# Gathers from the second tile's search on: an opening of eight takes, four more landing places, and per-set token rows

## The diff under test

The first set's numbers are spread over the partitions after chunk 9 (before: after chunk 13), and VectorE writes the gather indices just after the first operation of the second tile's search (before: after that search). Eight takes ("the opening") go through places 0, 4, 2 and 3, three of them inside the search's second half and five before the first `one_hots`; 28 instead of 32 takes lie between the spreads, in places 0, 1 and 4, the last ones in 0 and 1 alone. The token rows of sets 1 and 2 (`hrep`) are loaded separately, set 1's at gather 30 and set 2's at gather 40. The first four `weights` steps have a take each. 104 instead of 98 takes come before the `v` stage.

```diff
-S0_TAKES = 32
-S0_SLOTS = (0, 1, 4)
+NUMBERS_AT = 9
+OPENING = (0, 4, 2, 3, 0, 4, 2, 3)
+TAKES_IN_TOP = (2, 1)
+SPREAD_TAKES = 28
+S0_CYCLE, S0_LAST = (0, 1, 4), 6
+PAIRED = 8
 LATER_SLOTS = (0, 1, 2, 3)
-U_TAKES = (0, 0, 0, 1, 1, 4) + (7, 7, 7, 7, 7, 6, 6, 5, 4, 4)
-V_TAKES = N_TAKES - S0_TAKES - sum(U_TAKES)
+U_TAKES = (1, 1, 1, 1, 0, 4) + (7, 7, 7, 7, 7, 6, 6, 5, 4, 4)
+V_TAKES = N_TAKES - len(OPENING) - SPREAD_TAKES - sum(U_TAKES)
...
+        def slot_of(g):
+
+            if g < len(OPENING):
+                return OPENING[g]
+            if g < SET_G - S0_LAST:
+                return S0_CYCLE[(g - len(OPENING)) % len(S0_CYCLE)]
+            if g < SET_G + PAIRED:
+                return g % 2
+            return LATER_SLOTS[(g - SET_G - PAIRED) % len(LATER_SLOTS)]
...
+        ACT_OVER = {act_reaches(61.5): 7, act_reaches(69.5): 8}
...
+                if b in ACT_OVER:
+                    act.wait_ge(s_used, ACT_OVER[b])
...
+                if tt == 1:
+                    dve.wait_ge(s_rep, 1)
+                    for r_ in range(REP):
+                        rows = slice(r_ * SET_T, (r_ + 1) * SET_T)
+                        V.tensor_copy(gidx[rows], ps_rep[rows, :, 0, r_ * SET_G:(r_ + 1) * SET_G]).then_inc(s_gidx, 1)
                 top16([(gate[:, h], best_i[:, h].bitcast(U32), cand[:, h], cleft[:, h]) for h in range(PEER_H)])
...
                 for c in range(2):
+                    if tt == 1:
+                        for _ in range(TAKES_IN_TOP[c]):
+                            take(done)
+                            done += 1
...
+            while done < len(OPENING):
+                take(done)
+                done += 1
             dve.wait_ge(s_pkr, 2)
...
             for n in range(SPREADS):
                 one_hots(n)
-                while done < (n + 1) * S0_TAKES // SPREADS:
+                while done < len(OPENING) + (n + 1) * SPREAD_TAKES // SPREADS:
                     take(done)
                     done += 1
...
-                if g == S0_TAKES:
+                if g == SET_G - 2:
+                    pool.wait_ge(s_used, SET_G - S0_LAST)
+                    for r_ in range(REP):
+                        pool.dma_start(hrep[r_ * SET_T:(r_ + 1) * SET_T, 1], by_set[:, 1]).then_inc(s_hrep, 16)
+                if g == SET_G + PAIRED:
+                    pool.wait_ge(s_p0, HELD // BATCH)
                     pool.wait_ge(s_gmm, SPREADS)
-                    pool.wait_ge(s_used, S0_TAKES)
                     for r_ in range(REP):
-                        pool.dma_start(hrep[r_ * SET_T:(r_ + 1) * SET_T, 1:3], by_set[:, 1:3]).then_inc(s_hrep, 16)
+                        pool.dma_start(hrep[r_ * SET_T:(r_ + 1) * SET_T, 2], by_set[:, 2]).then_inc(s_hrep, 16)
                 if held is not None:
                     pool.wait_ge(s_used, held + 1)
-                elif g >= S0_TAKES:
-                    pool.wait_ge(s_p0, HELD // BATCH)
+                elif slot == 1:
+                    pool.wait_ge(s_pk, 2)
```

More of the change, by code:

```diff
@@ L333, in hybrid_block @@
         gathers, last_in = [], {}
+        def slot_of(g):
[6 more added lines that the diff above has]
+            return LATER_SLOTS[(g - SET_G - PAIRED) % len(LATER_SLOTS)]
         for g in range(N_TAKES):
-            slot = S0_SLOTS[g % len(S0_SLOTS)] if g < S0_TAKES else LATER_SLOTS[(g - S0_TAKES) % len(LATER_SLOTS)]
+            slot = slot_of(g)
             turn = sum(1 for other, _, _ in gathers if other == slot) + 1
@@ L347, in taken, with act_reaches @@
             return kind, s, g % SET_G
+        def act_reaches(kb):
+            return int((kb - 45.5) * 256) // N0
+        ACT_OVER = {act_reaches(61.5): 7, act_reaches(69.5): 8}
         def row_of(tensor, slot):
@@ L759, in _ @@
                 u_chunk((N_U + b) % 4, N_U + b, 0, N_U + b)
-                if b == EARLY - 7:
+                if b == NUMBERS_AT:
                     pe.wait_ge(s_hrow, 4)
-                    turn_picks(0)
                     pe.wait_ge(s_sel, 16)
@@ L765, in _ @@
                     for s_ in range(SETS):
-                        mm(ps_rep[:, s_, 0], sel_sb[:, s_], gidx_f[:], start=True, stop=True, skip_group_check=True)
+                        r = mm(ps_rep[:, s_, 0], sel_sb[:, s_], gidx_f[:], start=True, stop=True, skip_group_check=True)
+                    r.then_inc(s_rep, 1)
+                if b == EARLY - 7:
+                    turn_picks(0)
+                    pe.wait_ge(s_gidx, REP)
+                    for s_ in range(SETS):
                         r = mm(ps_rep[:, s_, 1], sel_sb[:, s_], pick_t[:, 0, 2].rearrange("p h k -> p (h k)"),
@@ L770, in _ @@
             turn_picks(1)
-            pe.wait_ge(s_gidx, REP)
             pe.wait_ge(s_grep, REP)
@@ L1092, in _ @@
                     picks_out(0)
-                    act.wait_ge(s_rep, 1)
+                    act.wait_ge(s_rep, 2)
                     for r_ in range(REP):
@@ L1447, in _, with take @@
             h_lower(h_hi)
+            def take(g):
+                kind, s_, k = taken(g)
+                slot, count, _ = gather_slot(g)
+                if kind == "u":
+                    if k == 0:
+                        dve.wait_ge(s_hrep, 64 * (s_ + 1))
+                    dve.wait_ge(s_gat[slot], count)
+                    V.scalar_tensor_tensor(gat[slot][:], gat[slot][:], 1.0, hrep[:, s_], ALU.mult, ALU.mult,
+                                           accum_out=dots[:, s_, k:k + 1]).then_inc(s_used, 1)
+                    return
+                if k == 0:
+                    dve.wait_ge(s_pact, s_ + 1)
+                    dve.wait_ge(s_used, g)
+                    own.did(V.tensor_tensor(pact[:, s_], pact[:, s_], gate_rep[:, s_], ALU.mult))
+                    own.did(V.memset(yacc[:, s_], 0.0)); own.settle()
+                dve.wait_ge(s_gat[slot], count)
+                if k:
+                    dve.wait_ge(s_used, g)
+                V.scalar_tensor_tensor(yacc[:, s_], gat[slot][:], pact[:, s_, k:k + 1], yacc[:, s_], ALU.mult,
+                                       ALU.add).then_inc(s_used, 1)
+            done = 0
             def top16(rows):
@@ L1507, in _ @@
                     own.did(V.tensor_reduce(pick_t[:, tt, c], e4, AX.X, ALU.add)); own.settle()
[L1508 to L1512, removed]
+                if tt == 0:
+                    first, second = (pick_t[:, 0, c].rearrange("p h k -> p (h k)") for c in range(2))
+                    V.scalar_tensor_tensor(gidx_f[:], first, float(NB), second, ALU.mult, ALU.add).then_inc(s_gidxf, 1)
                 dve.wait_ge(s_ge, tt + 1)
@@ L1517, in _ @@
                 V.tensor_tensor(gate, gate, tot.unsqueeze(2).to_broadcast(tri), ALU.mult).then_inc(s_pk, 1)
-                if tt == 0:
-                    first, second = (pick_t[:, 0, c].rearrange("p h k -> p (h k)") for c in range(2))
-                    V.scalar_tensor_tensor(gidx_f[:], first, float(NB), second, ALU.mult, ALU.add).then_inc(s_gidxf, 1)
+            while done < len(OPENING):
+                take(done)
+                done += 1
             dve.wait_ge(s_pkr, 2)
@@ L1537, in one_hots @@
                 r.then_inc(s_hot, 1)
[L1539 to L1559, removed]
             def weights(i):
@@ L1567, in _ @@
             dve.wait_ge(s_hrowd, 16)
-            done = 0
             for n in range(SPREADS):
                 one_hots(n)
-                while done < (n + 1) * S0_TAKES // SPREADS:
+                while done < len(OPENING) + (n + 1) * SPREAD_TAKES // SPREADS:
                     take(done)
```

## The program it belongs to

```python
v_top, i_top = lax.top_k(s, PEER_TOPK)
cand_s = (v_top[:, :, 0, :, None] + v_top[:, :, 1, None, :]).reshape(T, PEER_HEADS, -1)
...
best_s, best_pos = lax.top_k(cand_s, PEER_TOPK)
ids = jnp.take_along_axis(cand_i, best_pos, axis=-1)
g = jax.nn.softmax(best_s, axis=-1)
...
ub = jnp.take(u_tab, idb, axis=0)
act = jax.nn.gelu(jnp.einsum('tkd,td->tk', ub, xb).astype(jnp.float32))
vb = jnp.take(v_tab, idb, axis=0)
return jnp.einsum('tk,tkd->td', (gb * act).astype(xb.dtype), vb)
```

## Baseline

| what | value |
|---|---|
| time, median of 3 runs | 1849.15 us |
| span of the profiled execution | 1849.2 us |
| TensorE busy | 1746.1 us (94%) |
| VectorE busy | 1070.8 us (58%) |
| bytes moved by DMA | 672.99 MB, mean 364 GB/s |
| one `u` take, mean | 2288 ns |
| idle VectorE time before `v` takes, ended by a gather | 208.7 us |
| idle VectorE time before `u` takes, ended by a gather | 183.4 us |

### One profiled run, no edit

How to read it: one execution, slowest core, us unless ns; L and a number is a source line. 1 busy time by engine, 2 the same in 40 slices (tenths; PEclk the granted TensorE clock), 3 DMA queues, 4 the chain that set the end, 5 groups by cost and what they waited for, 6 DMA issues and landing times.

```text
span 1849.2 us, 26626 instructions
## 1 busy us (share of the span) xinstructions
PE 1746.1 (94%) x11476; PEld 1652.0 (89%) x11476; DVE 1070.8 (58%) x1396; ACT 265.0 (14%) x491; POOL 233.9 (13%) x211
## 2 busy tenths in 40 slices
PE   8999999998999999999999999999987988999996
PEld 6888888877999999999988899998887878899995
DVE  6668677797777978854445443444444545400545
ACT  2012311433631212210000000000000000000003
POOL 0000000000000022211222222222112222200210
PEclk9999999999999999999999999999999999999998
DMA  9999889886547699989999999999999999997991
GB/s 392 421 420 418 355 286 421 329 332 260 195 160 247 235 396 417 398 296 419 422 422 421 422 422 422 378 422 419 422 420 421 421 421 421 421 381 271 385 378 46
DMA packets 95517, 672.99 MB, mean 364 GB/s; under 512 B 12608, under 2 KB 13040, under 8 KB 14816
## 3 DMA queue, kind: packets, MB, share of 16 engines
q1 hardware_dynamic: 52368, 375.90, 50.5%
q0 software_dynamic: 29040, 208.50, 27.7%
q10 hardware_dynamic: 14016, 87.24, 12.2%
HBM read 665.41 MB, written 6.18 MB: 363 GB/s over the span
## 4 chain that ended last, share of the span: by engine, by line
PE 53%; DMA 34%; issue 4%; another core or an unknown queue 4%; DVE 4%; ACT 1%; SPq 0%; ACTq 0%; DVEq 0%
PE ps L522 33%; DMA wraw<-vtab 18%; DMA wraw<-wst 10%; PE ps L805 7%; DMA mod_first<-wmod 6%; PE ps L782 2%; PE ps L511 1%; PE ps L512 1%; PE ps L513 1%; PE ps L661 1%; PE ps L662 1%; PE ps L663 1%; DVE mod_first L1237 1%; DVE wlo L1397 0%
## 5 line engine op out<-in xcount | busy, mean ns | idle before, releaser
L522 PE MATMUL ps<-h,wraw 128*128 128x160 f32 (+1 forms) x4160 | 589.1, 301 | 20.4 <-ACT act_u L1076 9.5
L522 PEld LDWEIGHTS ps<-h,wraw 128*128 128x128 f32 x4160 | 571.0, 190 | 32.4 <-ACT act_u L1076 15.1
L1558 DVE SCALAR_TENSOR_TENSOR yacc<-gat,pact,yacc 128x2048 f32<-128x2048 f32 x96 | 225.6, 2350 | 210.1 <-DMA gat<-vtab,gidx 208.7
L1547 DVE SCALAR_TENSOR_TENSOR gat<-gat,hrep 128x2048 f32<-128x2048 f32 x96 | 219.6, 2288 | 183.5 <-DMA gat<-utab,gidx 183.4
L805 PE MATMUL ps<-p,vmore 128*128 128x160 f32 x2048 | 292.3, 303 | 22.9 <-DMA vmore<-vtab 22.9
L805 PEld LDWEIGHTS ps<-p,vmore 128*128 128x128 f32 x2048 | 283.6, 192 | 30.6 <-DMA vmore<-vtab 30.4
L805 PE MATMUL ps<-p,wraw 128*128 128x160 f32 x2048 | 290.0, 302 | 20.7 <-DMA wraw<-vtab 20.4
L805 PEld LDWEIGHTS ps<-p,wraw 128*128 128x128 f32 x2048 | 281.1, 191 | 28.9 <-DMA wraw<-vtab 28.3
L1671 POOL DMA_INDIRECT gat<-vtab,gidx x96 | 120.3, 1253 | 504.7 <-DVE yacc L1558 469.2
L522 PE MATMUL ps<-hid,wraw 128*128 128x256 f32 x832 | 180.7, 379 | 0.0
L522 PEld LDWEIGHTS ps<-hid,wraw 128*128 128x128 f32 x832 | 157.8, 190 | 21.1
(11 more groups left out here) (268 smaller groups left out, 1299.4 us busy)
## 6 DMA issues: line engine op xcount, KB each, us to landing
wraw<-wst SPq DMA_DIRECT2D x131, 1024.0 KB
wraw<-wst ACTq DMA_DIRECT2D x71, 1024.0 KB
mod_ring<-wmod SPq DMA_DIRECT2D x67, 1024.0 KB, 11.3
wraw<-vtab SPq DMA_DIRECT2D x64, 1024.0 KB
vmore<-vtab SPq DMA_DIRECT2D x64, 1024.0 KB
mod_first<-wmod SPq DMA_DIRECT2D x22, 1024.0 KB, 20.0
g_ring<-wmod ACTq DMA_DIRECT2D x7, 1024.0 KB, 12.9
x<-xT SPq DMA_DIRECT2D x4, 512.0 KB, 5.3
```

What stands on the lines that cost most here:

```text
L522: r = mm(ps_w[k % 2][:, 0:T - low], wraw[:, j, kk, :], src[:, kk, low:T], start=(kk == 0), stop=(kk == KD - 1))
L1547: V.scalar_tensor_tensor(gat[slot][:], gat[slot][:], 1.0, hrep[:, s_], ALU.mult, ALU.mult, accum_out=dots[:, s_, k:k + 1]).then_inc(s_used, 1)
L1558: V.scalar_tensor_tensor(yacc[:, s_], gat[slot][:], pact[:, s_, k:k + 1], yacc[:, s_], ALU.mult, ALU.add).then_inc(s_used, 1)
```

## A guess before measuring

It took TensorE as the limit while the gates are spread, and later the full DMA shared by gathers and blocks. Terms +8 - 5 - 3 + 1 gave about +1 us: 1849.5 us, between 1842 and 1857.

## On the chip

New time over old: 1.0058, so slower.

With the change the kernel takes 1860.52 us (median of 4 runs, 1856.4 to 1861.44) against 1849.62 us before (4 runs, 1848.31 to 1853.51): ratio 1.0058, 95% interval 1.0045 to 1.007. It is slower by 10.9 us; the forecast was 1849.5 us between 1842 and 1857. The profiled execution has a span of 1854.6 us; it belongs to the fastest of the four runs (1856.4 us), so it shows less of the loss than the median has.

A forecast was written before the change was run, and what follows sets the result against it.

The forecast's parts named there:

- the stop at the first spread of the gates: At the spreading: the first spread comes near 669 instead of 660.9; TensorE stands about 8 us and nothing there hides it.
- The rival: Theory B of the experiments: later full DMA stretches hide most of an added stop; at most 3 us, ratio under 1.002.
- the gain in the u stage: After the pause: gathers resume at about 850, TensorE is 8 us behind, the full stretch shrinks; about 3 us gained.
- set 2's rows: In the u stage's full stretch: set 2's token rows, now loaded inside it, cost about 1 us.
- The gain in the v stage: In the v stage: six fewer takes, each gather costing TensorE about 0.9 us; 5 us gained.
- The way to a slower end that was named: Last takes between spreads: two places, about 13 us a round, feed too slowly; TensorE held some 5 us more, 1856 us.

The follow-up runs named there:

- the change once more: The changed kernel run again unaltered, on the same chip as the run with seven takes ahead; 1860.28 us (4 runs), ratio 1.0064 to the kernel before.

## Afterwards

### Why the prediction was wrong

The forecast was about +1 us: 8 us lost to a stop at the first spread, 1 us for rows loaded in the full stretch, 5 us gained in the v stage and 3 us in the u stage. The kernel became 10.9 us slower.

**The main cause is the stop at the first spread of the gates, and it was foreseen but too small.** VectorE had 12.4 us free ahead of its first one-hots. Three takes in the search move the search's end to 652, five more follow, and the last of them waits for a gather that can start only when the fourth take has freed its place (issued at 654.41, taken at 663.13). The first one-hots came at 665.35 instead of 658.42; TensorE waited 6.7 us for them in the first trace and 8.8 to 10.3 us in three further ones with the same code up to that point. The wait is not all: behind it TensorE's granted clock is lower, 0.63 on average in the ten microseconds from 660 on, and the first matmuls behind the stop run at the lower of its two levels, 1.2 instead of 2.4 GHz (0.50 from 667 to 669). The spread behind the stop took 2.07 instead of 1.05 us and the next chunk, in the two traces of the change, 6.45 and 5.05 instead of 4.51 us. The Trainium skill (TensorE: Matmul & The Clock Gate, section "What's actually happening") says that the array runs at half its clock after it has been idle; the trace agrees, with 2.07 us for what takes 1.05. Wait and clock together put the chunks 9.7 and 10.3 us back in the two traces of the change; the forecast had 8 us and no term for the clock.

Two runs show that this is the cause. The kernel before, with VectorE held up at that one point by eight instructions of a take's length and nothing else changed, became slower by a ratio of 1.0051 (1.0032 to 1.007), 8 us; its stop was 5.5 us, shorter than the change's. The change with five takes ahead of the one-hots instead of eight came to 1.0013 (1.0003 to 1.0022): most of the loss is gone by the medians, though its one trace (of the slowest of ten runs) shows the later stages taking nearly all of the gain back. The rival, that the later full DMA hides such a stop, fails by the first of the two runs: the stop added to the kernel before came through to the end.

**The step that failed is the gain in the u stage.** The claim was that gathers resume at about the same time (850) while TensorE stands 8 us behind, so that the takes catch up earlier and the full stretch shrinks: 3 us won, less 1 us for set 2's rows, which are now loaded inside that stretch. TensorE was behind as forecast (9.2 and 9.6 us at chunk 48), but the last 79 chunks of the u stage took 375.9 and 377.9 us with the change instead of 372.5: 3.4 and 5.4 us lost. What the traces show in its place is when the takes resume, measured from the GeLU of chunk 48 (gathers pause there until the held activations of the first 48 chunks are used; it starts at 820.72 in the kernel before, 829.90 and 830.35 in the two traces of the change):

| trace | first gather behind the pause issued | its take | from issue to take | chunks 48 to 127 |
|---|---|---|---|---|
| before | 27.4 us | 35.2 us | 7.8 us | 372.5 us |
| before, with a stop ahead of the first one-hots | 27.9 us | 35.2 us | 7.3 us | 374.5 us |
| the change | 24.0 us | 38.8 us | 14.8 us | 375.9 us |
| the change once more | 28.1 us | 45.1 us | 17.0 us | 377.9 us |
| the change, seven takes ahead of the one-hots instead of eight | 23.8 us | 38.7 us | 14.9 us | 376.4 us |
| the change, five takes ahead | 32.1 us | 48.9 us | 16.8 us | 380.8 us |
| the change, the four takes of the first weights steps behind the sixth | 18.8 us | 36.2 us | 17.4 us | 375.6 us |
| the change, six takes back from the u to the v stage | 27.1 us | 43.8 us | 16.6 us | 377.1 us |

The later the takes resume, the longer the stage, with few exceptions. The takes then run against a full DMA (422 GB/s), one in about 5 us, and the later they start, the later TensorE gets the DMA for itself. The first two rows have the rows and takes of the kernel before; the 2.0 us between them show how far such a stage scatters. The gathers themselves left about when they did before, counted from the same chunk (24.0 and 28.1 us after it, before 27.4). What came late is their landing. The four loads of set 2's rows leave first (851.38), then the gathers (853.87), and the first of these is taken only at 868.67; in the kernel before, which had loaded its rows at 816.57, the gather that ended the pause was issued at 848.12 and taken at 855.88. Windows of the two kernels, first the change, around these loads:

```profile
852.00:864.00 12.00, 12.00 (x90) 12.00 (x89) 0.00 (x0) 0.61 (x2) 5.28 (x7) 1.00 0.97 265
864.00:876.00 12.00, 12.00 (x89) 11.81 (x88) 4.60 (x4) 1.03 (x4) 0.94 (x1) 1.00 1.01 421
...
820.00:832.00 12.00, 12.00 (x90) 12.00 (x89) 2.63 (x2) 0.91 (x3) 1.78 (x2) 1.00 1.00 223
836.00:848.00 12.00, 11.55 (x85) 11.33 (x84) 7.41 (x6) 0.61 (x2) 0.00 (x0) 1.00 1.01 421
```

Behind the loads the DMA engines are busy throughout and move 265 and 223 GB/s; with blocks and gathers alone they move 421. Twelve microseconds at 265 instead of 421 GB/s are 4.4 us of the full DMA, an estimate from these rows; the forecast had 1 us for the rows, without a working. The kernel before paid this while the gathers paused, the change in front of the full stretch. No run moved these loads alone, so that they make the takes late, and the late takes the stage longer, is read off these traces and not shown by an experiment.

**The gain in the v stage was taken too large.** It was to be 5 us for six takes fewer. Behind the last GeLU of the u stage the three traces with 94 takes there have 656.0, 652.6 and 651.0 us, the five with 88 takes 648.6 to 651.1 us: 3.5 us between the means, with a spread of 5 us among equals. Six takes put back into the v stage cost 1 to 2 us against the change, which the intervals don't tell from nothing. The forecast's 0.9 us for a gather came from one pair of windows of the kernel before; these figures give 0.2 to 0.6 us, and its true size stays open.

Put together from these traces: about 10 us for the stop (mean of 9.7 and 10.3) and 4.4 us in the u stage (mean of 3.4 and 5.4), less 3.5 us in the v stage, give an estimate of 10.9 us. That it meets the measured difference to the tenth is chance, as the parts scatter by 2 to 5 us. Against the forecast about 2 us of the miss lie in the stop, 6.4 in the u stage (4.4 lost where 2 were to be won) and 1.5 in the v stage. The two single traces of the change are only 5.4 and 7.7 us longer than that of the kernel before, which is the trace with the longest v stage of all eight; both belong to the fastest of their runs (1856.4 and 1858.83 us).

**The way to a slower end that was named, two places that feed the last takes too slowly so that TensorE waits some 5 us, was met only in part.** In the change the spreads from chunk 24 to 48 run as before (134.8 us). With seven takes ahead of the one-hots instead of eight the first wait shrinks to 2.05 us, and then TensorE waits 3.69 us near 809, where gathers leave 5 to 15 us apart; the chunks lose 6.9 us there. With five ahead they lose 2.5 us, and the ratio is still 1.0013 and not under 1 though the early stop is gone. In these traces the shortage begins with the one gather behind the loads of set 1's rows, for which the forecast had no term: VectorE waits 9.1 and 9.0 us for it, and 6.3 and 6.9 us in the two traces of the change, where its lead was just long enough.

### What to carry to other kernels

An engine's free time before a point that another engine waits for can be filled only with work whose inputs are there: add up the chain (place freed, issue, landing, instruction) for the last piece put ahead of that point, not only the durations of the instructions. A stop of the busiest engine costs more than its wait when the clock falls with it (here 9.7 us for a wait of 6.7), and a full stretch later need not hide it. Loads that are moved need a price of their own, from the rate that the DMA shows beside them and not from their bytes alone. When an early wait is removed, look at once for the next one.

### What the runs showed of the hardware

The gathers' issue by GpSimd became longer when a take was running. GpSimd's timeline of the change:

```profile
617.89 0.94 POOL L1707 DMA_INDIRECT gat<-utab,gidx  x1 [0.30 <-issue]
632.27 2.50 POOL L1707 DMA_INDIRECT gat<-utab,gidx  x1 [13.44 <-DVE gat L1482]
...
654.41 2.75 POOL L1707 DMA_INDIRECT gat<-utab,gidx  x1 [9.53 <-DVE gat L1482]
657.46 1.91 POOL L1707 DMA_INDIRECT gat<-utab,gidx  x1 [0.30 <-issue]
...
661.89 0.93 POOL L1707 DMA_INDIRECT gat<-utab,gidx  x1 [0.31 <-issue]
```

and two of VectorE's takes:

```profile
654.05 2.29 DVE L1482 SCALAR_TENSOR_TENSOR gat<-gat,hrep 128x2048 f32<-128x2048 f32 x1
656.27 2.29 DVE L1482 SCALAR_TENSOR_TENSOR gat<-gat,hrep 128x2048 f32<-128x2048 f32 x1
```

In these rows an issue without a take beside it lasts 0.93 to 0.94 us. The one at 654.41 lasted 2.75 us: the take from 654.05 on ended at 656.34, and the issue 0.8 us after that, at 657.16; the one at 657.46 ended 0.8 us after the take that began at 656.27. So the issue of a gather under a take ends only 0.8 us after that take, as if it had waited for it. This held the eighth gather, the one that the stop waits for, by 1.8 us (2.75 less 0.94). The Trainium skill (SBUF — State Buffer, section "Who interferes with whom") says that a VectorE instruction with two inputs in SBUF contends with a GpSimd instruction that reads SBUF; a take has two such inputs and a gather reads its row numbers, and the trace agrees, with 1.91 to 2.75 us instead of 0.94.

Behind loads of token rows by GpSimd the DMA engines were full at a low rate: from 852 to 864, behind four such loads of 256 KB in the first trace of the change, they were busy for 97% of the time and moved 265 GB/s, and 421 GB/s in the twelve microseconds after that, with blocks and gathers alone.
